# A two-layer hybrid decoder: the sample's last recurrent step placed inside the final projection, its products in strips, small outputs and page loads moved

### Which function is being tuned?

```python
# layer 0 (attention + gMLP), prompt and sample; the sample attends to 64 cached pages of each sequence
hp, (k1, v1, lf1, _) = even_mixer(hp, *ew, past=None)
hs, (k2, v2, lf2, vb2) = even_mixer(hs, *ew, past=(cache_k[j], cache_v[j], cache_logf[j], page_table))
# layer 1 (mLSTM), prompt and sample
hp, (c1, n1, m1, b1) = mlstm_mixer(hp, *ow, C0, n0, m0, buf0)
hs, (c2, n2, m2, b2) = mlstm_mixer(hs, *ow, state_c[j], state_n[j], state_m[j], state_conv[j])
y_prompt, y_sample = rmsnorm(hp, final_g), rmsnorm(hs, final_g)

def mlstm_mixer(h, ...):
    xc, z, o, ig, fg = _split(rmsnorm(h, g) @ w_in, (C_WIDTH, C_WIDTH, C_WIDTH, C_HEADS, C_HEADS))
    xconv = silu(causal_conv(xc, buf, cw, cb))
    q, k, v = headwise products of xconv, xconv, xc (4 heads of 256)
    # per chunk (the sample: per token): h = (Sm v + a q C) / den;  C_new = a C + k^T v;  n_new, m_new alike
    y = (sigmoid(o) * headwise_norm(hc) * ng + skip * xconv) * silu(z)
    return h + y @ w_out, (C, n, m, new_buf)
```

### Which lines change?

- Attention: key and q strips are turned first into four banks in rotation, the `c` turns lie between the first score products; SyncE's queue issues only the first strips and then the pages; the later strips, the values and the residuals are issued by GpSimd's queue.
- The sample's products of 8 rows are put into strips of 32 output partitions: its output projection of layer 0 (two strips), its layer-1 projection (four, then two), q/k/v (three), the state products (four heads), its final projection (two).
- The prompt's `conv`, `m`, `n` and `c` outputs are stored from the last tile's body, the last states copied by ScalarE, in the tile's order ahead of the `y2` store.
- `finish` is gone. The final projection of 17 tiles stands in the sample's block: it begins after the sample's q/k/v, and the recurrent step runs one token at a time behind tiles 1, 2, 4, 5, 7, 8, 10 and 11, with all four heads' state (1 MB) in one transfer and three buffers. v is spread over partitions by a DMA broadcast in place of a product. There is one pair of banks for the projection instead of two.
- The sample's convolution taps 0 to 2 are worked out ahead of its projection's end.

```diff
-        turns = [("k", t, 0) for t in range(4)] + [("c", g, 0) for g in range(GR)] + [("q", u, 0) for u in range(2)] + [("m", 0, 0)]
+        turns = [("k", t, 0) for t in range(4)] + [("q", u, 0) for u in range(2)] + [("c", g, 0) for g in range(GR)] + [("m", 0, 0)]
...
+        def t_bank(e):
+
+            return (T, Y, O, Z)[e % 4] if e < t_end[0] - 1 else T
...
+            for n in range(early):
+                stage_in(sp, n)
+            sp.wait_ge(pages_in, 16)
+            for k in range(PAIRS):
...
+            values_in(0)
...
-            for y in range(2 * NT):
-                pool.wait_ge(h_ready, y + 1)
-                pool.dma_start(io["h1"][(y // 2) * P:(y // 2 + 1) * P, 512 * (y % 2):512 * (y % 2) + 512], xh[y % 2][:]).then_inc(x_put[y % 2], 16)
-                if y + 2 < 2 * NT:
-                    residual_in(y + 2)
+            got = early
+            for i in range(STEPS + TAIL):
+                while got < len(loads) and loads[got] < t_end[min(i + 3, STEPS + TAIL)]:
+                    stage_in(pool, got)
+                    got += 1
+                if i % 8 == 0 and 1 <= i // 8 < GR:
+                    values_in(i // 8)
+                lag = 2 if i < STEPS else 0
+                for y in range(last_y[max(0, i - lag)] if i != STEPS else last_y[i - 2], last_y[i + 1 - lag] if i >= lag else 0):
+                    residual_out(y)
...
-            for e in range(t_end[0] - 1):
+            for e in range(t_end[0] - GR):
                 turn(e)
             for n in range(first[1]):
                 score_queries(n)
+                if n + 1 < GR:
+                    turn(t_end[0] - GR + n)
...
-                for m in range(2):
-                    for k in range(KC):
-                        op = nc.tensor.matmul(S1[0:NB, m, :], sT[:, k, :], w_out[:, k, 512 * m:512 * m + 512], start=k == 0, stop=k == KC - 1)
+                for k in range(KC):
+                    for m in range(2):
+                        op = nc.tensor.matmul(S1[32 * m:32 * m + NB, m, :], sT[:, k, :], w_out[:, k, 512 * m:512 * m + 512],
+                                              start=k == 0, stop=k == KC - 1)
...
+                    else:
+                        with nc.allow_non_contiguous_dma(reason="small outputs"):
+                            wait_stage(sp, q["a_xc"], t)
+                            for c in range(KC):
+                                sp.dma_start(io["conv_prompt"][:, c * P:(c + 1) * P].rearrange("j p -> p j"), xcT[:, c, P:P + 3]).then_inc(last_out, 16)
+                            wait_stage(sp, q["d_m"], t)
+                            sp.dma_start(io["m_prompt"].rearrange("o h -> h o"), mrow[:]).then_inc(last_out, 16)
+                            sp.wait_ge(c_ready, 8)
+                            sp.dma_start(io["n_prompt"].rearrange("o (h c p) -> p (o h) c", p=P, c=2), state[:, :, :, CD]).then_inc(last_out, 16)
+                        sp.dma_start(io["c_prompt"].rearrange("(h c p) v -> p (h c) v", p=P, c=2), state[:, :, :, 0:CD].rearrange("p h c v -> p (h c) v")).then_inc(last_out, 16)
...
-                sp.wait_ge(c_ready, 8)
-                sp.dma_start(io["c_prompt"].rearrange("(h c p) v -> p (h c) v", p=P, c=2), state[:, :, :, 0:CD].rearrange("p h c v -> p (h c) v")).then_inc(last_out, 16)
-                with nc.allow_non_contiguous_dma(reason="small outputs"):
-                    sp.dma_start(io["n_prompt"].rearrange("o (h c p) -> p (o h) c", p=P, c=2), state[:, :, :, CD]).then_inc(last_out, 16)
-                    wait_stage(sp, q["d_m"], NT - 1)
-                    sp.dma_start(io["m_prompt"].rearrange("o h -> h o"), mrow[:]).then_inc(last_out, 16)
-                    for c in range(KC):
-                        sp.dma_start(io["conv_prompt"][:, c * P:(c + 1) * P].rearrange("j p -> p j"), xcT[:, c, P:P + 3]).then_inc(last_out, 16)
...
+                for n in range(8):
+                    act.wait_ge(c_made, 8)
+                    nc.scalar.activation(state[:, n // 2, n % 2, :], B[n][:, 0:A1], ACT.Copy).then_inc(c_ready, 1)
...
-                for n in range(8):
-                    dve.wait_ge(c_made, 8)
-                    nc.vector.tensor_copy(state[:, n // 2, n % 2, :], B[n][:, 0:A1]).then_inc(c_ready, 1)
...
-            SLOTS = 6
-
-            C = ([s2.sb(f"C{i}", [P, 2, CD])[:] for i in range(SLOTS // 2)]
-                 + [w[:, i, D:D + 2 * CD].rearrange("p (c v) -> p c v", c=2) for i in range(SLOTS // 2)])
+            fresh = [s2.sb(f"fresh{i}", [P, 2 * CD]) for i in range(3)]
...
+            SLOTS = 3
+            C = [w[:, i, D:3 * D].rearrange("p (h c v) -> p h c v", h=CH, c=2) for i in range(SLOTS)]
+            spot = lambda i: w[:, 3 + i // 2, D + (i % 2) * D:2 * D + (i % 2) * D]
+            y, hr, o = ([spot(2 * j + i) for i in range(2)] for j in range(3))
+            yT = [spot(6 + i).rearrange("p (k n) -> p k n", k=KC) for i in range(2)]
+            g_final = spot(8)
+            v_bc = [buf[:, i, :] for i in range(2)]
...
+            STRIP = (32, 64, 0, 0, 96, 32)
+            BANK = (B[1], B[2], B[3], B[6], B[4], B[5])
+            QKV = (0, 32, 64)
+            T, O = (B[4], B[5]), (B[6], B[7])
...
+            LAST_TOKEN = max(token_at)
...
+                sp.wait_ge(step.sem, done("proj1"))
                 for k in range(KC):
-                    sp.dma_start(w[:, k, 0:D], io["odd_w_out"][k * P:(k + 1) * P, :]).then_inc(w_final_in, 16)
...
-                for i in range(len(PAIRS)):
-                    sp.wait_ge(updated, i + 1)
-                    sp.dma_start(new[i], C[i % SLOTS]).then_inc(c_out[i % SLOTS], 16)
-                    old = i - SLOTS // 2
-                    if old >= 0 and old + SLOTS < len(PAIRS):
-                        sp.wait_ge(c_out[old % SLOTS], 16 * (old // SLOTS + 1))
-                        sp.dma_start(C[old % SLOTS], state[old + SLOTS]).then_inc(c_in[old % SLOTS], 16)
...
+                for t in range(NT + 1):
+                    if t + 2 < NT:
+                        gated(t + 2)
...
+                    sp.wait_ge(normed, t + 1)
+                    if t < NT:
+                        sp.dma_start(io["y_prompt"][t * P:(t + 1) * P, :], o[t % 2]).then_inc(o_out[t % 2], 16)
+                    else:
+                        sp.dma_start(io["y_sample"], o[t % 2][0:NB, :]).then_inc(o_out[t % 2], 16)
+                    if t + 2 <= NT:
+                        residual(t + 2)
...
+                def spread_in(b):
...
+                    act.dma_start(v_bc[b % 2], io["v_spread"][b, :].partition_broadcast(P)).then_inc(v_in[b % 2], 16)
+
+                def token(b):
+                    if b:
+                        act.wait_ge(updated, CH * b)
+                        act.dma_start(new[b - 1], C[(b - 1) % SLOTS]).then_inc(c_out[(b - 1) % SLOTS], 16)
+                    if 2 <= b + 1 < NB:
+                        if b + 1 >= SLOTS:
+                            act.wait_ge(c_out[(b + 1) % SLOTS], 16 * ((b + 1) // SLOTS))
...
+                def tile(t):
...
+                    for m in range(2):
+                        dve.wait_ge(projected, 2 * t + m + 1)
+                        src = O[m][0:c, :] if t < NT or m == 0 else y[0][0:NB, 512:D]
+                        V.tensor_tensor(o[r][0:c, 512 * m:512 * m + 512], hr[r][0:c, 512 * m:512 * m + 512], src, ALU.add).then_inc(summed, 1)
...
+                mix()
+                dve.wait_ge(g_in, 16)
+                for t in range(NT + 1):
+                    tile(t)
+                    if t == TURN_Q:
+                        spread()
+                    if t in token_at:
+                        token(token_at[t])
+                    if t == FINAL:
+                        final1()
+                    if t == FINAL + 1:
+                        final2()
...
-                step.wait(pe, "project")
-                for j in range(6):
+                step.wait(pe, "proj1")
+                for group in ((2, 0, 1, 4), (3, 5)):
                     for k in range(KC):
-                        nc.tensor.matmul(B[1 + j][0:NB, :], xT[:, k, :], w[:, k, 512 * j:512 * j + 512], start=k == 0, stop=k == KC - 1)
+                        for j in group:
+                            op = nc.tensor.matmul(BANK[j][STRIP[j]:STRIP[j] + NB, :], xT[:, k, :], w[:, k, 512 * j:512 * j + 512],
+                                                  start=k == 0, stop=k == KC - 1)
+                    if len(group) == 4:
+                        op.then_inc(step.sem, 1)
                 for k in range(KC):
                     op = nc.tensor.matmul(B[7][0:NB, 0:8], xT[:, k, :], w[:, k, GATES:GATES + 8], start=k == 0, stop=k == KC - 1)
                 op.then_inc(step.sem, 1)
+
+                def turn(t):
+                    if t:
+                        pe.wait_ge(yT_ready, t)
+                    if t < NT:
+                        pe.wait_ge(y_in[t % 2], 16 * (t // 2 + 1))
+                        for k in range(KC):
```

(225 more changed lines are left out.)

451 lines of the change are left out of this document (180 added, 271 removed).

### Where does the old version spend its time?

The page is one execution under the profiler, slowest core; times in us unless marked ns, Lnnn a source line. Parts: engine busy times, 40 slices in busy tenths (PEclk is TensorE's granted clock), DMA queues, the critical chain, the costliest instruction groups (busy, mean ns, idle before and its releaser), DMA issues. The chain is left out here.

```text
span 3767.6 us, 44919 instructions
## 1 busy us (share of the span) xinstructions
PE 3344.3 (89%) x14089; PEld 1804.3 (48%) x14089; DVE 2082.4 (55%) x3086; ACT 1048.4 (28%) x2524; POOL 117.7 (3%) x220
## 2 busy tenths in 40 slices
PE   2999999999589888999897599999999999667799
PEld 1444444444244333333333467767677677412343
DVE  1777877787568666887774034434434434313211
ACT  1011111111264544654562122322322332112111
POOL 0000000000100000000000000000000000000000
PEclk8999999999699999999998799999999999877899
DMA  5566666666456455555553500000000000325222
GB/s 211 172 191 194 191 207 194 194 200 191 155 163 211 145 155 160 160 165 166 157 168 117 196 12 11 22 11 11 22 11 17 17 11 17 17 77 159 101 103 74
DMA packets 242862, 448.06 MB, mean 119 GB/s; under 512 B 38337, under 2 KB 69057, under 8 KB 241658
## 3 DMA queue, kind: packets, MB, share of 16 engines
q1 hardware_dynamic: 222410, 412.12, 35.5%
q0 software_dynamic: 5696, 18.88, 1.5%
q10 hardware_dynamic: 14592, 15.24, 1.2%
HBM read 390.16 MB, written 55.98 MB: 118 GB/s over the span
## 5 line engine op out<-in xcount | busy, mean ns | idle before, releaser
L524 PE MATMUL ep_PJ<-ep_w,ep_xT 128*128 128x512 f32 x1792 | 782.1, 595 | 10.4 <-ACT ep_xT L384 10.4
L524 PEld LDWEIGHTS ep_PJ<-ep_w,ep_xT 128*128 128x128 f32 x1792 | 337.7, 191 | 420.3 <-issue 413.9
L1778 PE MATMUL mb_B<-ml_w,mp_xT 128*128 128x512 f32 x1024 | 446.4, 594 | 0.0
L445 DVE TENSOR_TENSOR ep_kpage<-ep_kpage,ep_q_bc 128x1024 f32<-128x1024 f32 x256 | 311.1, 1215 | 130.5 <-DMA ep_kpage<-in_cache_k_dram 130.3
L1036 ACT ACTIVATE at_vpage<-at_vpage,g_scores 128x64 f32<-128x64 f32 x1008 | 253.0, 337 | 258.4 <-DMA at_vpage<-in_cache_v_dram 258.4
L453 DVE TENSOR_REDUCE g_scores<-ep_kpage 128x1024 f32 (+1 forms) x256 | 311.3, 1216 | 11.5 <-DVE ep_kpage L445 3.3
L1133 DVE TENSOR_TENSOR at_acc<-at_acc,at_vpage 128x1024 f32<-128x1024 f32 x240 | 293.7, 1224 | 21.3 <-ACT at_vpage L1036 11.8
L1778 PEld LDWEIGHTS mb_B<-ml_w,mp_xT 128*128 128x128 f32 x1024 | 192.0, 190 | 230.1 <-issue 229.6
L1080 DVE TENSOR_REDUCE at_mpart<-at_S 128x2 f32<-128x1024 f32 (+3 forms) x160 | 170.2, 1064 | 220.1 <-PE at_S L1202 136.1
L1791 PE MATMUL mb_B<-mp_xT,ml_w 128*128 128x128 f32 x2048 | 253.3, 290 | 0.0
L1791 PEld LDWEIGHTS mb_B<-mp_xT,ml_w 128*128 128x128 f32 x2048 | 250.9, 206 | 0.0
(11 more groups left out here) (457 smaller groups left out, 3627.6 us busy)
## 6 DMA issues: line engine op xcount, KB each, us to landing
ep_kpage<-in_cache_k_dram SPq DMA_DIRECT2D x512, 256.0 KB, 2.9
at_vpage<-in_cache_v_dram SPq DMA_DIRECT2D x512, 256.0 KB, 3.0
ep_w<-in_even_w_in_dram SPq DMA_DIRECT2D x8, 1796.0 KB, 30.5
ml_w<-in_odd_w_in_dram SPq DMA_DIRECT2D x24, 512.0 KB
ep_x<-in_x_prompt_dram SPq DMA_DIRECT2D x16, 512.0 KB
scratch_mix<-ep_mixed SPq DMA_DIRECT2D x16, 512.0 KB, 3.0
at_stage<-scratch_mix SPq DMA_DIRECT2D x32, 256.0 KB, 3.8
at_xh<-in_x_prompt_dram POOLq DMA_DIRECT2D x32, 256.0 KB, 3.4
```

The lines of the kernel that those rows point to most:

```text
L445: nc.vector.tensor_tensor(kpage[i][:], kpage[i][:], q_bc[r][:].unsqueeze(1).to_broadcast([P, 2, AW]), ALU.mult).then_inc(pr[i], 1)
L524: op = nc.tensor.matmul(BANK[name][:], xT[r][:, k, :], w[:, k, COL[name]:COL[name] + 512], start=k == 0, stop=k == KC - 1)
L1778: op = nc.tensor.matmul(B[banks[m]][:], xT[:, k, :], w[:, k, col + 512 * m:col + 512 * m + 512], start=k == 0, stop=k == KC - 1)
```

### How fast was the old version?

| | us |
|---|---|
| median of 3 runs | 3759.83 (3758.01 to 3762.87) |
| profiled execution, its own time | 3769.57 |
| its span | 3767.6 |
| layer 0, prompt attention and value pages | about 1010 to 2056 |
| sample's end of layer 0 | 2056 to 2086 |
| layer 1, prompt | 2086 to 3265 |
| last stores of it, until the next block's first load | 3265 to 3300 |
| sample's layer 1: to the last qkv product / to the first state product / recurrence / end | 3300 to 3387 / 3412 / 3485 / 3502 |
| final projection and norm | 3504 to 3768 |

### What was expected?

Behind the prompt's layer 1 it saw a serial chain with TensorE mostly idle, then a final projection bound by TensorE. Stores (25) and earlier first product (170) make 195: 3760 - 195 + 13 - 6.5 - 8 - 12 = about 3550 us, range 3515 to 3595.

### Did it help?

The kernel now needs 5.4% less time.

The median fell from 3759.55 us (3758.01 to 3762.87) to 3555.36 us (3554.06 to 3556.54): ratio 0.9463, 95% interval 0.9447 to 0.9479, 204 us. The profiled execution of before took 3769.57 us, 10 us above its median; that of after took 3556.27.

What follows compares the result with a forecast made beforehand.

Steps and rivals of the forecast that it cites:

- That one distance: Sample's layer-1 block: with q/k/v in strips the first final product starts some 41 us into it instead of 211: 170 us.
- 13 us back into the loop: Final-projection loop: eight tokens and two turns are added to it, about 13 us of TensorE.
- 6.5 us off for the sample's tile: Final projection: the sample's tile, half of 27.8 us, halves, saving 6.5 us.
- state transfers of 1 MB would hide: Final-projection loop: state transfers of 1 MB have over 14 us each and should hide.
- The estimate of 16 us: Sample's layer-1 projection: four and then two strips make 43.7 us about 16, from layer 0's 0.13 us a pass.
- Taps ahead: Sample's layer 1, projection's end (3350 us) to the turn (3371.6 us): taps already done save about 12 us.
- Stores: End of the prompt's layer 1: small stores issued from the last tile's body start the next block 25 us earlier.
- the attention term: Attention stage, whose pages also wait on ring space: only 12 us saved, an estimate from the table's waits.
- Layer-0 output projection in strips: Sample's layer-0 output projection: putting it in strips saves 8 us.
- The way to a slower time: Attention: GpSimd's late strips, over 1.3 us in each of 160 steps, plus stalled loop, lost overlap: near 3780 us; slower 0.02.

### Why was the prediction right, and where its steps missed?

The main cause: the final projection, 17 tiles that keep TensorE busy, now starts 33.7 us after the start of the sample's layer-1 projection instead of 205.0 us, and the sample's recurrent step, which held it back, runs beside it. That one distance is 171 us of the 213 us between the two profiled spans; 170 were predicted. It splits as follows.

- The recurrence beside the loop, 72 us, of which 11 return. With all eight tokens run ahead of the loop, in their new form, the first final product came 73.0 us after q/k/v instead of 0.9, the 16 prompt tiles took 233.8 us instead of 244.8, and the kernel took 3613.1 us instead of 3555.4. The prediction put 13 us back into the loop and took 6.5 us off for the sample's tile, 6.5 us net; the loop grew by 4.4 (the sample's tile, two strips: 7.0 us of products where it had 13.9, and 0.9 us of waiting). That state transfers of 1 MB would hide was right: ahead of the loop a token came every 7 to 9 us from the third on, the tiles last 14.6 us, and in the loop TensorE shows no wait for a state.
- The rest of the stretch behind q/k/v, 51 us. Even ahead of the loop the recurrence ends 71.1 us after q/k/v, where before took 96.8 us with 32 smaller transfers and v spread by products: 25.6 us come with the new form. That run has the transfers, the strips and the spreading of v together and can't tell them apart. Behind the last token 27.5 us shrink to 1.9. Of these, 17.3 us (3484.1 to 3501.3) were the sample's last vector chain, which the changed kernel and that run both have inside the loop, so this is overlap too; the rest were its store, the change of blocks, and the loop's first load and transposes. The prediction had all of it in its 170 us without telling it apart.

The stretch in before: the last q/k/v products, the last state products, the end of the vector chain and its store.

```profile
3383.68 3.62 PE L2130 MATMUL mb_B<-ml_wv,md_xcT 128*8 128x256 f32 x16
...
3483.03 1.03 PE L2155 MATMUL mb_B<-md_C,md_qTm 128*8 128x256 f32 x4 [0.99 <-DMA md_C<-in_state_c_dram]
...
3500.02 1.21 DVE L2104 SCALAR_TENSOR_TENSOR md_sz<-md_qs,md_sz 8x1024 f32<-8x1024 f32 x1
3501.34 0.29 SPq L1950 DMA_DIRECT2D scratch_y_sample<-md_sz  x1
```

- Strips, 28 us in the layer-1 projection. With all six products on the same output partitions it took 43.4 us instead of 15.4, and the kernel 3578.1 us. The estimate of 16 us, carried over from the layer-0 projection that already ran in strips, held. The Trainium skill's page "TensorE: Matmul & The Clock Gate" (section "Why this matters for your kernels") advises to put small products at output partitions 32j so that each lands in a column group of its own, and gives 2.38 times for three of them. The traces agree, with 2.8 times (43.4 to 15.4 us) for a group of four and one of two.
- Taps ahead, 12 us. From the projection's end to the next transposes it was 20.9 us before (3350.8 to 3371.6) and is 8.6 us now; 12 were predicted. The size is right, but the taps are only part of it: VectorE's work on taps 0 to 2, now done beside the projection, takes 7.3 us (3264.2 to 3271.5), and nearly 4 us are the gates' small arithmetic, which stood ahead of the taps before (3355.1 to 3358.8) and now comes behind them (3284.5). No run separates the two. q/k/v in strips makes up the remaining 7 us.

The steps that missed:

- Stores: 25 us were estimated for issuing the small stores early, 20.1 came (18.6 by the run with the stores put back, which took 3573.9 us). The step that failed is that the n, c and y2 stores, left behind the tile, would be through so soon. The n output is 1,024 single elements, issued at 3236.7 us ahead of the other two. The elements themselves pass in about 1 us. But from 3239.5 to 3244.4 us the DMA engines, about seven tenths busy, move 3 to 26 GB/s of the c and y2 stores; the bulk of these moves only then, until 3250 us, and the next block starts at 3253.4. With the stores put back, c and y2 stand ahead of all single elements and move their 1.5 MB in about 5 us without such a pause. No run moved the n store alone, so that its elements cause the pause is likely and not shown. The Trainium skill's page "DMA: Bandwidth & Descriptors" (section "Specifications") gives 512 bytes as the least transfer for line rate. The trace agrees: with the stores put back, 1,370 packets under 512 bytes kept all engines mostly nine tenths busy for some 15 us and moved 0.01 MB.

DMA busy tenths and GB/s in 40 slices: first after, 3236 to 3250 us, then with the stores put back, 3237 to 3250 us.

```profile
DMA  0000278999979395948929299358987897765565
GB/s 0 0 0 0 2 7 181 339 208 155 18 15 15 9 20 12 20 12 18 26 3 20 15 18 44 64 73 129 181 181 202 225 260 260 269 222 214 208 228 211
```

```profile
DMA  0000699989989999999776599979999999998999
GB/s 0 0 0 0 277 416 302 365 328 359 337 243 365 343 350 350 350 337 121 7 7 5 4 3 1 1 0 0 1 1 1 1 1 1 1 1 0 0 0 0
```

- Attention: 12 us were taken, from the waits in the table of before; the two traces have 18.4 us up to the sample's block. 8 us are the start: turned strips go to four banks in rotation, the `c` turns lie between the first scores, and the waits of 0.7 us after each turn are gone. All five profiled kernels with this order reach the first score product at 1012.4 to 1014.3 us, before did at 1020.9. 3.8 us are the block's end. The 6.6 us in the stage itself can't be put down to the change: the same attention code took 1009 to 1020 us in four traces, and with strips, values and pages back on one queue it took 1016. The waits from which the term was estimated did not fall: ScalarE waits 264.2 us for pages after the change and 258.4 before, TensorE 63.4 us for exponentials and 58.2 before. So the term's size owes nothing to its reason.
- Layer-0 output projection in strips: 8 us predicted, 7.3 came. Its products take 8.7 us where they took 16.7, and 0.6 us go to a copy of the second strip that before did not need.

```profile
2063.36 16.69 PE L1367 MATMUL at_S<-g_w_out,at_PT 128*8 128x512 f32 x32 [0.31 <-ACT at_PT L1327]
```

```profile
2044.88 8.67 PE L1392 MATMUL at_S<-g_w_out,at_PT 128*8 128x512 f32 x32 [0.32 <-ACT at_PT L1349]
```

So one large term was right, and that the sum came within 5 us of the median is in part luck. The stores were 5 us too large and the loop 2 us too dear. Whether the attention term was too small can't be told: the 213 us between the traces are 9 more than the 204 between the medians, since the one profiled execution of before was 10 us slower than its median, and it has the longest attention stage of the six traces. If the 9 us lie there, attention gained some 9 us and not 18, and the 12 were too large as well. The way to a slower time, GpSimd's queue delivering strips late in each step, did not occur: the stage took no longer than before. Its sum was loose as well: 160 steps of 1.3 us are 208 us, and with the 58 us that the kernel lost when the tokens ran ahead of the loop it would end near 3815 us, not 3780.

What stays open: where the 10 us of before's profiled execution lie; what exactly held the block's end for 3.8 us more when the strips were on SyncE's queue; and how the 25.6 us of the recurrence's new form divide among its transfers, its strips and the spreading of v.

### What carries over to other kernels?

When a serial chain with an idle TensorE stands ahead of a loop that TensorE bounds, look for what the loop's first iteration truly needs, start it there, and feed the chain into the loop's slack; check that one piece of the chain (here a token, 7 to 9 us alone) is shorter than an iteration (14.6 us). Ask what the chain costs in its new form without the overlap before all is put down to overlap: here 26 us came with the new form, wherever the tokens stood. Put small products into different strips of output partitions, and issue stores of single elements as soon as their data exist, with nothing urgent behind them: here 18.6 us.

### What did the runs show of the hardware that was not expected?

- Large stores behind a store of single elements came late: in after, with 1,024 elements ahead of them, the DMA engines were about seven tenths busy for 5 us (3239.5 to 3244.4) at 3 to 26 GB/s, and the 1 MB and 0.5 MB stores, issued within 2 us of the n store, held a rate over 180 GB/s only from about 3246 us on. The same pause shows in the three other traces with this order, and not where the two stores stood ahead of the elements.
- The attention stage varies by 10 us among executions of the same code (1009.4, 1013.0, 1019.8 and 1019.8 us), more than the queues' change brought. Distances within a block, from one trace, were the better measure for terms of a few us: 28.2 us for the strips, where the medians gave 23 and the ratios 28.
- The granted clock was 0.50 to 0.54, near the lower of its two levels (1.2 GHz), in the stretches in which TensorE was mostly idle (3240 to 3260 us in after, 3388 to 3412 before), and 1.00, the higher one (2.4 GHz), throughout the loop, with the tokens' small products in it.
